# Carried-state products of the RWKV stage: in one block of eight, or each beside its head's other products

### What is the reference?

```python
def _rwkv7_scan(r, decay, k, v, kk, a):
    def step(state, inp):
        r_t, w_t, k_t, v_t, kk_t, a_t = inp
        s_kk = jnp.einsum('bhvk,bhk->bhv', state, kk_t)
        state = (state * w_t[:, :, None, :]
                 - s_kk[..., None] * (kk_t * a_t)[:, :, None, :]
                 + v_t[..., None] * k_t[:, :, None, :])
        return state, jnp.einsum('bhvk,bhk->bhv', state, r_t)
    ...
    _, ys = lax.scan(step, jnp.zeros((bsz, h, n, n), F32), xs)
```

### What was edited?

The block of eight carried products that stood ahead of the other products is taken apart: each carried product now stands directly ahead of its own head's product with M (or R1 and R2). Each starts its own accumulation, where before only the first of each of the two banks did. The number of products, their sizes, and the waits are unchanged.

```diff
-                def carried(ps, T):
-
-                    for q in range(4):
-                        for a_ in range(2):
-                            pe.mm(ps[:, 512 * a_ + 64 * q:512 * a_ + 64 * q + 64], row(T)(a_, q),
-                                  kstate[64 * a_:64 * a_ + 64, 4 * hg + q, :], q == 0, False)
...
-                        if b == 1:
-                            carried(ps, aT)
                         for q in range(4):
                             for a_ in range(2):
                                 o = ps[:, 512 * a_ + 64 * q:512 * a_ + 64 * q + 64]
+                                if b == 1:
+                                    pe.mm(o, row(aT)(a_, q), kstate[64 * a_:64 * a_ + 64, 4 * hg + q, :], True, False)
                                 pe.mm(o, M[:, 4 * a_ + q, :], vh[:, head(a_, q), :], b == 0, True,
                                       event=K("rw.mv") if q == 3 and a_ else None)
...
-                if b == 1:
-                    carried(ps, rT)
                 for q in range(4):
                     for a_ in range(2):
                         o = ps[:, 512 * a_ + 64 * q:512 * a_ + 64 * q + 64]
+                        if b == 1:
+                            pe.mm(o, rT[64 * a_:64 * a_ + 64, q, :], kstate[64 * a_:64 * a_ + 64, 4 * hg + q, :],
+                                  True, False)
                         pe.mm(o, R1[:, 4 * a_ + q, :], vh[:, head(a_, q), :], b == 0, False)
                         pe.mm(o, R2[:, 4 * a_ + q, :], nu8[:, 4 * a_ + q, :], False, True,
                               event=K("rw.y") if a_ and q == 3 else None)
```

### Where does the old version spend its time?

The page is one execution under the profiler, slowest core; times in us unless marked ns, Lnnn a source line. Parts: engine busy times, 40 slices in busy tenths (PEclk is TensorE's granted clock), DMA queues, the critical chain, the costliest instruction groups (busy, mean ns, idle before and its releaser), DMA issues.

```text
span 3193.3 us, 42675 instructions
## 1 busy us (share of the span) xinstructions
PE 3014.0 (94%) x18308; PEld 2156.1 (68%) x18308; DVE 1551.8 (49%) x1862; ACT 838.0 (26%) x926; POOL 264.0 (8%) x245
## 2 busy tenths in 40 slices
PE   8999998999999999999999999799999999999998
PEld 6777777999877633333333333378778879997886
DVE  4465565574556422222222222439986554444655
ACT  3342223444434311101110110100001334443343
POOL 2042111000000000000000000064330000000000
PEclk9999999999998999999999999899999999999899
DMA  7543222455564699999999999733333465886443
GB/s 246 152 137 100 74 69 80 126 168 181 200 197 163 237 420 425 425 425 425 425 425 425 425 425 425 287 119 117 121 119 119 145 171 137 177 188 154 97 155 138
DMA packets 215216, 722.08 MB, mean 226 GB/s; under 512 B 16171, under 2 KB 18635, under 8 KB 164717
## 3 DMA queue, kind: packets, MB, share of 16 engines
q1 hardware_dynamic: 210716, 702.22, 62.5%
q0 software_dynamic: 3216, 14.97, 1.3%
q10 hardware_dynamic: 1088, 2.10, 0.2%
HBM read 717.13 MB, written 2.10 MB: 225 GB/s over the span
## 4 chain that ended last, share of the span: by engine, by line
PE 73%; DMA 12%; DVE 10%; ACT 3%; issue 1%; POOL 0%; DVEq 0%; ACTq 0%
PE psum L137 72%; DMA t<-in_w_up 12%; DVE t L283 7%; ACT t L254 2%; DVE t L294 1%; PE psum L143 1%; ACT t L256 1%; DVE t L306 0%; DVE t L298 0%; POOL t L328 0%; DVE t L269 0%; ACT L256 0%; ACT L254 0%; DMA t<-in_x 0%; DVE t L275 0%
## 5 line engine op out<-in xcount | busy, mean ns | idle before, releaser
L137 PE MATMUL psum<-t,t 128*128 128x256 f32 (+10 forms) x17230 | 2922.0, 379 | 127.9 <-DVE t L283 71.2
L137 PEld LDWEIGHTS psum<-t,t 128*128 128x128 f32 (+4 forms) x17230 | 2066.7, 175 | 944.0 <-issue 582.3
L283 DVE TENSOR_TENSOR t<-t,t 128x1024 fp32r<-128x1024 f32 (+6 forms) x642 | 786.7, 1225 | 501.5 <-ACT t L254 468.5
L254 ACT ACTIVATE t<-t 128x1024 fp32r<-128x1024 f32 (+8 forms) x521 | 528.5, 1014 | 926.7 <-PE psum L137 667.8
L283 DVE TENSOR_TENSOR t<-t,psum 128x1024 f32<-128x1024 f32 (+3 forms) x265 | 246.3, 930 | 737.0 <-PE psum L137 436.3
L254 ACT ACTIVATE t<-psum 128x1024 f32<-128x1024 f32 (+5 forms) x278 | 213.8, 769 | 1386.5 <-PE psum L137 1294.6
L328 POOL TENSOR_TENSOR t<-t,t 128x1024 f32<-128x1024 f32 (+9 forms) x125 | 206.7, 1653 | 527.1 <-DVE t L283 243.2
L283 DVE TENSOR_TENSOR t<-psum,t 128x1024 f32<-128x1024 f32 (+5 forms) x125 | 100.3, 802 | 137.4 <-PE psum L137 110.0
L143 PE MATMUL psum<-t,t 128*128 128x128 f32 (+1 forms) x566 | 85.6, 289 | 31.0 <-DVE t L294 18.1
L143 PEld LDWEIGHTS psum<-t,t 128*128 128x128 f32 (+1 forms) x566 | 65.4, 146 | 68.7 <-issue 39.7
L83 POOL DMA_DIRECT2D t<-in_s_lr x1 | 0.6, 574 | 1186.1 <-DVE t L306 1186.1
(11 more groups left out here) (65 smaller groups left out, 236.7 us busy)
## 6 DMA issues: line engine op xcount, KB each, us to landing
t<-in_w_gate SPq DMA_DIRECT2D x128, 1024.0 KB, 16.8
t<-in_w_up SPq DMA_DIRECT2D x128, 1024.0 KB, 18.8
t<-in_w_down SPq DMA_DIRECT2D x128, 1024.0 KB, 17.7
t<-in_w_in SPq DMA_DIRECT2D x160, 512.0 KB, 4.3
t<-in_w_in_odd SPq DMA_DIRECT2D x128, 512.0 KB, 5.2
t<-in_w_in_even SPq DMA_DIRECT2D x96, 512.0 KB, 3.8
t<-in_w_out SPq DMA_DIRECT2D x32, 512.0 KB, 4.4
t<-in_w_pg SPq DMA_DIRECT2D x32, 512.0 KB, 4.2
```

Source lines behind the costliest of these rows:

```text
L137: ins = self.e.matmul(o, l, r, start=start, stop=stop, skip_group_check=True)
L254: self.put(self.e.activation(o, i, f, scale=scale), event)
L283: self.put(self.e.tensor_tensor(o, a, b, op), event)
```

### How fast was the old version?

| | |
|---|---|
| median of three runs | 3190.27 us (3188.45 to 3195.11) |
| the profiled execution's own time | 3195.11 us |
| its span in the trace | 3193.3 us |
| TensorE matmul (PE) busy | 3014.0 us, 94% |
| TensorE weight load (PEld) busy | 2156.1 us, 68% |
| VectorE busy | 1551.8 us, 49% |
| ScalarE busy | 838.0 us, 26% |
| chain that ended last, by engine | PE 73%, DMA 12%, DVE 10%, ACT 3% |

### What happened to the run time?

Run time went up by 0.84%.

The changed kernel took 3215.69 us (median of four runs, 3209.98 to 3226.59) against 3189.55 us: the ratio is 1.0084, 95% interval 1.0062 to 1.0105, so about 26 us slower. The profiled execution has a span of 3213.3 us. One later execution of the changed kernel, at 4360.22 us, ran in a slow state and is left out of its ratio.

The account below looks back on a forecast made before the run. The prediction took TensorE to bound the four changed places; 3.2 us of lost overlap plus 5.6 to 11 us for row-count changes gave 9 to 14 us more, so 3200 us, within 3190 to 3208 us.

Parts of the forecast that it names:

- TensorE bounds these places and added time reaches the end whole: Both second-block halves, four places: TensorE is the limit, busy all 15.00 us around the first rw.y; added time arrives nearly whole.
- carried products lose a cheap neighbour on the opposite rows: Carried products, now between 128-row products: 64 records cost 119 ns instead of 69 ns, adding 3.2 us.
- each change of row count costs about 0.2 us: Changes into a carried product rise from 4 to 32; about 0.2 us for each of these 28.
- the two figures forecast: Cost of 28 more row-count changes: 5.6 us with little for the way back, 11 us with it as dear.
- a sum of 9 to 14 us: Whole kernel: row-count changes plus 3.2 us of lost overlap add 9 to 14 us, predicted time 3200 us.
- The two terms: In the changed tiles: lost overlap of carried products, 3.2 us, and changes of row count, 5.6 to 11 us.
- The strongest case against: 64-row weights load beside a 128-row matmul after all; time stays at 3191 us (within 0.2% given 0.38).

### Why was the prediction wrong?

The main cause of the outcome is the alternation of 64-row with 128-row products on TensorE: the stalls at the changes of row count, with the lost overlap of the 64-row products, cost about 12 us at the full clock, and during the alternation the granted clock fell from 1.00 to 0.5, which cost about 14 us more. With the changed order kept and only the row counts made equal, the kernel took 3195.02 us beside 3193.16 us for the kernel before, ratio 1.0007 (0.9996 to 1.0018), against 1.0084 for the change itself.

- **That TensorE bounds these places and added time reaches the end whole: right.** The four stretches around the changed tiles grew by 7.25, 7.17, 5.83 and 5.86 us, together 26.1 us; the medians differ by 26 us. (The two profiled spans differ by 20.0 us, as the clock also dips elsewhere, at places that move between executions.)
- **That carried products lose a cheap neighbour on the opposite rows, 3.2 us in all: about right, and small.** In the trace of the kernel before, 64-row records on opposite halves start in pairs 7 ns apart, every 0.11 us. With all carried products made 128-row, which takes that overlap away and leaves no change of row count, the stretch around a `rw.mv` tile went from 11.06 to 11.80 us, which would be 3.0 us for all four tiles.
- **That each change of row count costs about 0.2 us, or twice that with the way back, and that carried products are entered 28 times more: the size was right.** With the 64-row products in pairs on opposite halves, which keeps their overlap, a tile in which the clock stayed at 1.00 lost 0.87 us for three more entries, 0.29 us for the way in and back. For 28 that is 8 us, between the two figures forecast, 5.6 and 11 us. (With two heads in a tile alternating singly it was 0.79 us for two entries, 0.4 us each, but that holds the lost overlap too.)
- **That this is all, a sum of 9 to 14 us and 3200 us: wrong, and this is the step that failed.** The two terms were sized about right: in the new order one head of `rw.mv` takes 0.73 us at the full clock and one of `rw.y` 0.95 us. Eight heads make 5.8 and 7.6 us, where the tiles took 2.85 and 4.66 us before; over the four tiles that is about 12 us more. What the sum lacked is a term for the clock, which was taken to stay where it was, without a reason given. In the kernel before it was 1.00 in all four stretches; in the changed one its mean was 0.72, 0.72, 0.73 and 0.84, and to that go the other 14 of the 26.1 us. The same four records of a `rw.mv` head took 0.73 us at 1.00 and 1.24 us at 0.5, and eleven unchanged 512-column products behind the first tile went from 2.8 to 4.7 us.
- **The strongest case against, that 64-row weights load beside a 128-row matmul after all, and nothing is lost: did not happen.** At the full clock of the changed kernel the next weights begin to load 0.20 us after the start of the matmul before them where the row count changes; in a run of 128-row products it is 0.06 us.

The Trainium skill, on the page "TensorEngine Tiling (Array Packing)", section "Key Properties", states that changing the tiling mode, as against moving to another tile of the same mode, drains TensorE. The runs agree: 0.29 us for the way in and back, and no such stall once the row counts are equal. On the page "TensorE: Matmul & The Clock Gate", section "What's actually happening", the Trainium skill states that a monitor sets the clock by how busy the array has been recently. The trace agrees that the clock follows what the engine does, but its busy column would not have told: the records show TensorE busy without a gap from 433.19 to 439.00 us of the changed kernel, and the clock fell to 0.5 in that time.

What stays open is how much alternation makes the clock fall. With two alternating heads of eight it fell in both `rw.mv` tiles and in neither `rw.y` tile; with the 64-row products in pairs it fell in both `rw.mv` tiles and in one of the two `rw.y` stretches (0.90). In the kernel before, 32-row and 128-row products of 512 columns alternate from 253.02 to 260.39 us with the clock at 1.00 throughout, so alternation alone does not make it fall; those products are longer, at 1.05 us each. `rw.mv` and `rw.y` differ in what runs ahead (short bursts with idle time in front of `rw.mv`, 512-column products in front of `rw.y`), which may be a reason; that was not tried by itself. With the twelve 512-column products put into the middle of `rw.mv`, all changes kept, the clock still fell in one of two stretches (18.04 us at 0.72) and less in the other (15.46 us at 0.89).

### What carries over to other kernels?

Group small matmuls by the rows that they contract over: a block of eight 64-row products costs one change, eight single ones among 128-row products cost eight, at 0.3 us here for the way in and back, 0.4 us with the lost overlap of the 64-row neighbours. When a change makes TensorE stall between short products, put a second figure beside the sum, with the stretch and the work behind it at half the clock, because a stretch that shows 1.00 before need not after. Where a layout must alternate, alternating in pairs on opposite row halves lost 0.2% here in place of 0.84%.

### What was not expected of the hardware?

The clock fell in stretches in which the records show TensorE busy without a gap. At 0.5 the four alternating records of a head in `rw.mv` took 1.24 us against 0.73 us at 1.00, 1.7 times as long and not twice, so part of their time does not follow the clock. Unchanged work behind them nearly follows it: at 0.5 the 512-column products start 0.43 us apart, in place of 0.23 us in the kernel before.
